# Block-wise norms, a split value product around the turn, weight splits behind gated units, and first taps on ScalarE, in a two-layer hybrid trunk

### What does this kernel compute?

```python
def rms_norm(x, g):
    return x * lax.rsqrt(jnp.mean(x * x, axis=-1, keepdims=True) + EPS) * g

def pool_mixer(h, w_grp, b_grp, scale):      # trailing means over 2, 4, 8, 16 tokens, minus the token
    y = jnp.einsum("bsgc,gcd->bsgd", pooled, w_grp) + b_grp
    return y.reshape(B, S, D) * scale

def conv_module(h, ...):
    a = h @ pw1_w + pw1_b
    u = a[..., :D] * jax.nn.sigmoid(a[..., D:])
    v = depthwise_conv(u, dw_w) + dw_b       # causal, 31 taps
    v = jax.nn.silu(layer_norm(v, ln_g, ln_b))
    return v @ pw2_w + pw2_b

def reference(x, mem, ...):
    mem_n = rms_norm(mem, mem_norm_g)
    for i in range(2):
        hn = rms_norm(x, mix_pre_g[i])
        y = pool_mixer(hn, ...) if i == 0 else conv_module(hn, ...)
        x = x + rms_norm(y, mix_post_g[i])
        y = mem_cross_attention(rms_norm(x, xa_pre_g[i]), mem_n, ...)
        x = x + rms_norm(y, xa_post_g[i])
        hn = rms_norm(x, ffn_pre_g[i])
        y = swiglu(hn, ...) if i == 0 else moe_swiglu(hn, ...)
        x = x + rms_norm(y, ffn_post_g[i])
    return x
```

### Which lines change?

The square, the inverse root and the residual are waited for block by block, each block with semaphores of its own; the last unit of a product finishes block 0 first and signals it (`s_first`). In the two mixers the bias (and scale) of a block moves into the loop of `add_to_residual`. The inputs of the mixers are scaled by VectorE (`scaled_rows`) and transposed, instead of multiplied with a diagonal. The second half of the values stands around the turn of the attention's input. The second mixer's square stands ahead of the key pair's copy. In the convolution the weight splits stand behind the gated unit and stop at the first value unit; the first tap of chunks 0 to 4 is done by ScalarE.

```diff
@@ add_to_residual (VectorE)
                 dve.wait_ge(s_row[row_index % ROW_SLOTS], 16 * (row_index // ROW_SLOTS + 1))
-                for b in (1, 0):
-                    if b == 0:
-                        dve.wait_ge(s_sq, NB * i + 1)
+                for b in range(NB):
+                    if first is not None:
+                        dve.wait_ge(*((s_first, first) if b == 0 else (s_used, used)))
+                    if made is None:
+                        dve.wait_ge(s_sq[b], i + 1)
+                    else:
+                        made(b)
                     nc.vector.tensor_tensor(t[:, b, :], src[:, b, :], row[:, row_index % ROW_SLOTS, :], ALU.mult
-                                            ).then_inc(s_t, 1)
-                root_inverse(name)
-                dve.wait_ge(s_t, NB * k + NB)
-                for b in range(NB):
+                                            ).then_inc(s_t[b], 1)
+                    dve.wait_ge(s_t[b], k + 1)
+                    dve.wait_ge(s_inv[b], i + 1)
                     nc.vector.scalar_tensor_tensor(out=res[:, b, :], in0=t[:, b, :], scalar=stat[:, 2, i, b:b + 1],
...
@@ first mixer (VectorE); the second mixer has conv_rows(b) likewise
             ahead(U["pool"] + SPLIT)
-            dve.wait_ge(s_used, U["pool"] + 1)
             for r in (1, 2):
                 dve.wait_ge(s_row[r], 16)
-            for b in range(NB):
+
+            def pool_rows(b):
                 nc.vector.tensor_tensor(tok_b[:, b, :], y_tok[:, b, :], row[:, 1, :], ALU.add).then_inc(s_pb, 1)
                 dve.wait_ge(s_pb, 2 * b + 1)
                 nc.vector.tensor_tensor(tok_b[:, b, :], tok_b[:, b, :], row[:, 2, :], ALU.mult).then_inc(s_pb, 1)
-            dve.wait_ge(s_pb, 2 * NB)
-            add_to_residual("post_mix0", tok_b, 3, tok_c)
+                dve.wait_ge(s_pb, 2 * b + 2)
+
+            add_to_residual("post_mix0", tok_b, 3, tok_c, made=pool_rows, first=FIRST["post_mix0"], used=U["pool"] + 1)
@@ input of the second mixer (VectorE)
-            root_inverse("mix1")
-            norm_diagonal("mix1", 0)
+            scaled_rows("mix1", tok_b)
+            chunks_rest("mix1", "mix1", 0)
             ahead(U["pw1"] + SPLIT)
-            chunks_rest("mix1", "mix1")
@@ GpSimd
-            root_inverse("post_ffn0")
-            pool.wait_ge(s_t, 3 * NB)
+            for b in range(NB):
+                block_root_inverse("post_ffn0", b)
+                block_root_inverse("mix1", b)
...
             load_row(8)
-            root_inverse("mix1")
             scale_keys(1, 6, NC)
@@ ScalarE
-            statistics("post_ffn0", y_tok, tok_b, banks=True)
+            statistics("post_ffn0", y_tok, tok_b, first=FIRST["post_ffn0"], used=U["k1d"])
+            statistics("mix1", res, tok_b, "ffn0")
             ahead(U["k1d"] + SPLIT)
             key_pair_out("k1d", 6, 4)
+            chunks_out("mix1", "mix1", 0)
             ahead(U["pw1"] + SPLIT)
-            statistics("mix1", res, tok_b, "ffn0")
-            chunks_out("mix1", "mix1")
...
             for c in range(NC):
-                ahead(U["pw1"] + c + 1 + SPLIT)
                 act.wait_ge(s_used, U["pw1"] + c + 1)
...
+                if 1 <= c <= PE_CHUNKS[0]:
+                    act.wait_ge(s_u, c)
+                    nc.scalar.activation(chan_b[:, c - 1, :], conv_u[:, c - 1, 0:S], ACT.Identity, scale=gain("dw_w", c - 1),
+                                         bias=gain("dw_b", c - 1)).then_inc(s_tap, 1)
+                ahead(min(U["pw1"] + c + 1 + SPLIT, U["v1a"] + 1))
@@ convolution (VectorE)
             for c in range(NC):
-                ahead(U["pw1"] + c + 1 + SPLIT)
                 gated_unit(c)
+                ahead(min(U["pw1"] + c + 1 + SPLIT, U["v1a"] + 1))
                 if c >= 2:
                     taps(TAPS_PW1)
...
-            ahead(U["pw2"] + 2)
+            ahead(U["pw2"] + 1)
@@ attention (TensorE)
+                half_values(U[f"v{layer}b"], 6, x_high, x_low, (0,))
                 turn(f"xa{layer}", res, 0)
-                pe.wait_ge(s_vc, 4 * (layer + 1))
-                chan_product(U[f"q{layer}"], s_qc, NC * layer, f"xa{layer}", None, high, low)
+                half_values(U[f"v{layer}b"], 6, x_high, x_low, (1,))
+                chan_product(U[f"q{layer}"], s_qc, NC * layer, f"xa{layer}", None, high, low, 4 * (layer + 1))
@@ convolution (TensorE)
-            pe.wait_ge(s_u, NC)
             for i in range(TAPS * len(PE_CHUNKS)):
                 n, j = i // TAPS, i % TAPS
+                if j == 0:
+                    pe.wait_ge(s_u, (NC - 1, NC, NC)[n])
```

More of the change, by code:

```diff
@@ L96 @@
 TURN = {n: i for i, n in enumerate(("mem", "mix0", "xa0", "ffn0", "mem_again", "mix1", "xa1", "ffn1"))}
-XN = {n: i for i, n in enumerate(("mem", "mix0", "mix1"))}
+XS = {n: i for i, n in enumerate(("mix0", "mix1"))}
 XT = {n: i for i, n in enumerate(("mem", "pooled", "xa0", "o0", "ffn0", "mem_again", "mix1", "z", "xa1", "o1", "ffn1",
@@ L100 @@
 RES = {n: i for i, n in enumerate(("mix0", "xa0", "ffn0", "mix1", "xa1"))}
+BEFORE = {"xa0": "post_mix0", "ffn0": "post_xa0", "mix1": "post_ffn0", "xa1": "post_mix1"}
+FIRST = {n: i + 1 for i, n in enumerate(("post_mix0", "post_xa0", "post_ffn0", "post_mix1", "post_xa1"))}
 POST = {n: i for i, n in enumerate(("post_mix0", "post_xa0", "post_ffn0", "post_mix1", "post_xa1", "post_ffn1"))}
@@ L402, in root_inverse, with block_root_inverse @@
             def root_inverse(name):
[L404 to L407, removed]
+                for b in range(NB):
+                    block_root_inverse(name, b)
+            def block_root_inverse(name, b):
+                i, o = STAT[name], slice(b, b + 1)
+                pool.wait_ge(s_sq[b], i + 1)
+                nc.gpsimd.tensor_scalar(stat[:, 1, i, o], stat[:, 0, i, o], 1.0 / D, EPS, ALU.mult, ALU.add).then_inc(s_mean[b], 1)
+                pool.wait_ge(s_mean[b], i + 1)
                 pool.wait_ge(s_mh, 1)
-                nc.gpsimd.tensor_tensor(stat[:, 2, i, :], stat[:, 1, i, :], minus_half[:, :], ALU.pow).then_inc(s_inv, 1)
+                nc.gpsimd.tensor_tensor(stat[:, 2, i, o], stat[:, 1, i, o], minus_half[:, o], ALU.pow).then_inc(s_inv[b], 1)
             root_inverse("mem")
@@ L433, in _ @@
             root_inverse("post_xa0")
-            pool.wait_ge(s_t, 2 * NB)
+            for b in range(NB):
+                pool.wait_ge(s_t[b], 2)
             load_row(7)
@@ L437, in _ @@
             scale_keys(1, 0, 6)
-            root_inverse("post_ffn0")
-            pool.wait_ge(s_t, 3 * NB)
+            for b in range(NB):
+                block_root_inverse("post_ffn0", b)
+                block_root_inverse("mix1", b)
+            for b in range(NB):
+                pool.wait_ge(s_t[b], 3)
             load_row(8)
-            root_inverse("mix1")
             scale_keys(1, 6, NC)
+            root_inverse("post_mix1")
             pool.wait_ge(s_p2, NB)
             load_row(9)
-            root_inverse("post_mix1")
             root_inverse("xa1")
@@ L541, in ahead, with statistics @@
                     at[0] += 1
-            def statistics(name, src, junk, updated=None, made=None, banks=False):
+            def statistics(name, src, junk, updated=None, made=None, first=None, used=None, blocks=range(NB)):
                 i = STAT[name]
-                for b in range(NB):
+                for b in blocks:
                     if updated is not None:
-                        act.wait_ge(s_res, NB * RES[updated] + b + 1)
+                        act.wait_ge(s_res[b], RES[updated] + 1)
                     if made is not None:
                         act.wait_ge(made[0], made[1] * (b + 1))
-                    if banks and b == 1:
-                        act.wait_ge(s_t, NB * POST[name] + 1)
+                    if first is not None:
+                        act.wait_ge(*((s_first, first) if b == 0 else (s_used, used)))
                     nc.scalar.activation(junk[:, b, :], src[:, b, :], ACT.Square,
-                                         accum_out=stat[:, 0, i, b:b + 1]).then_inc(s_sq, 1)
+                                         accum_out=stat[:, 0, i, b:b + 1]).then_inc(s_sq[b], 1)
             def chunks_out(turn, gain_name, bank0=4, high=xth, chunks=range(NC)):
@@ L610, in attention @@
                 ahead(U[f"o{layer}"] + 3 + SPLIT)
-                act.wait_ge(s_used, U[f"o{layer}"] + 4)
-                statistics(f"post_xa{layer}", y_tok, tok_b, banks=True)
+                statistics(f"post_xa{layer}", y_tok, tok_b, first=FIRST[f"post_xa{layer}"], used=U[f"o{layer}"] + 4)
                 ahead(U[f"o{layer}"] + 4 + SPLIT)
@@ L646, in _ @@
             ahead(U["v0b"] + SPLIT)
-            half_values_out("v0b", 1, 6)
             attention(0)
@@ L654, in _ @@
             statistics("ffn0", res, tok_b, "xa0")
-            act.wait_ge(s_inv, STAT["ffn0"] + 1)
+            for b in range(NB):
+                act.wait_ge(s_inv[b], STAT["ffn0"] + 1)
```

(73 more changed lines are left out.)

70 lines of the change are left out of this document (37 added, 33 removed).

### Where does the old version spend its time?

The page is one execution under the profiler, slowest core; times in us unless marked ns, Lnnn a source line. Parts: engine busy times, 40 slices in busy tenths (PEclk is TensorE's granted clock), DMA queues, the critical chain, the costliest instruction groups (busy, mean ns, idle before and its releaser), DMA issues.

```text
span 1627.9 us, 22055 instructions
## 1 busy us (share of the span) xinstructions
PE 1572.6 (97%) x7712; PEld 1325.2 (81%) x7712; DVE 1287.1 (79%) x1499; ACT 1087.4 (67%) x1409; POOL 82.3 (5%) x106
## 2 busy tenths in 40 slices
PE   7999999998989997999999999999999999999997
PEld 7898888887988886888888888888888888888885
DVE  6846444545698655799999999999999998998997
ACT  6645434445566654778777777778778777777774
POOL 1501000000000000003000000000000000000200
PEclk9999999999999998999999999999999999999999
DMA  9544454554420345697999999999999999999993
GB/s 380 189 147 169 181 185 180 209 201 166 156 104 27 142 155 233 255 377 260 376 382 372 385 372 367 386 376 375 377 377 374 376 374 380 371 381 376 393 396 130
DMA packets 66588, 464.51 MB, mean 285 GB/s; under 512 B 7376, under 2 KB 7520, under 8 KB 12384
## 3 DMA queue, kind: packets, MB, share of 16 engines
q1 hardware_dynamic: 62160, 447.98, 71.6%
q0 software_dynamic: 4096, 14.69, 2.3%
q10 hardware_dynamic: 272, 1.05, 0.2%
HBM read 457.91 MB, written 5.78 MB: 285 GB/s over the span
## 4 chain that ended last, share of the span: by engine, by line
PE 58%; issue 31%; DVE 6%; POOL 2%; ACT 1%; DMA 1%; POOLq 0%; DVEq 0%; ACTq 0%
PE ps L315 56%; DVE buf_b L1093 3%; PE ps L1484 1%; DVE w_lo L299 1%; POOL buf_k L420 1%; PE ps L1602 0%; POOL stat L409 0%; DMA buf_b<-mem 0%; PE ps L1311 0%; DMA row<-rows 0%; POOL stat L406 0%; PE ps L1593 0%; DVE res L883 0%; DVE buf_b L961 0%; PE ps L1550 0%
## 5 line engine op out<-in xcount | busy, mean ns | idle before, releaser
L299 DVE TENSOR_TENSOR w_lo<-raw,w_hi 128x1024 fp32r<-128x1024 f32 x838 | 982.5, 1222 | 196.0 <-ACT w_hi L292 195.2
L292 ACT ACTIVATE w_hi<-raw 128x1024 fp32r<-128x1024 f32 x838 | 842.5, 1056 | 325.7 <-PE ps L315 319.2
L315 PE MATMUL ps<-w_hi,xt_hi 128*128 128x512 f32 x1552 | 614.1, 396 | 2.4 <-DVE xt_lo L1121 1.8
L315 PE MATMUL ps<-w_lo,xt_hi 128*128 128x512 f32 x1552 | 605.9, 390 | 0.0
L315 PE MATMUL ps<-w_hi,xt_lo 128*128 128x512 f32 x1552 | 604.2, 389 | 0.0
L315 PEld LDWEIGHTS ps<-w_hi,xt_hi 128*128 128x128 f32 x1552 | 291.4, 188 | 67.7 <-issue 5.6
L315 PEld LDWEIGHTS ps<-w_lo,xt_hi 128*128 128x128 f32 x1552 | 291.3, 188 | 62.3
L315 PEld LDWEIGHTS ps<-w_hi,xt_lo 128*128 128x128 f32 x1552 | 291.7, 188 | 58.1
L315 PE MATMUL ps<-w_hi,hn_hi 128*128 128x512 f32 (+1 forms) x304 | 117.3, 386 | 3.1 <-DVE hn_lo L865 1.7
L315 PE MATMUL ps<-w_lo,hn_hi 128*128 128x512 f32 (+1 forms) x304 | 116.6, 384 | 0.0
L315 PE MATMUL ps<-w_hi,hn_lo 128*128 128x512 f32 (+1 forms) x304 | 116.6, 384 | 0.0
(11 more groups left out here) (227 smaller groups left out, 1048.7 us busy)
## 6 DMA issues: line engine op xcount, KB each, us to landing
raw<-stream SPq DMA_DIRECT2D x419, 1024.0 KB, 6.8
row<-rows POOLq DMA_DIRECT2D x10, 512.0 KB, 4.2
y_rows<-buf_b POOLq DMA_DIRECT2D x7, 512.0 KB, 6.6
buf_b<-mem SPq DMA_DIRECT2D x2, 1024.0 KB, 6.0
res<-x SPq DMA_DIRECT2D x1, 1024.0 KB, 12.9
buf_a<-stream SPq DMA_DIRECT2D x1, 1024.0 KB, 6.9
buf_v<-stream SPq DMA_DIRECT2D x1, 1024.0 KB, 8.9
buf_b<-stream SPq DMA_DIRECT2D x1, 1024.0 KB, 4.7
```

The source lines that it names most:

```text
L292: nc.scalar.activation(w_hi[:, r % SPLIT, o], source(u, early)[:, o], ACT.Copy).then_inc(s_hi, 1)
L299: ins = nc.vector.tensor_tensor(w_lo[:, r % SPLIT, o], source(u, early)[:, o], w_hi[:, r % SPLIT, o].bitcast(F32), ALU.subtract)
L315: mm = nc.tensor.matmul(out_ap, lhs, rhs, start=start and i == 0, stop=stop and i == 2)
```

### How long did it take before?

| | |
|---|---|
| time, median of 3 runs | 1629.1 us (1629.07 to 1629.88) |
| the profiled execution's own time | 1629.74 us |
| its span in the trace | 1627.9 us |
| TensorE busy | 1572.6 us (97%) |
| VectorE busy | 1287.1 us (79%) |
| ScalarE busy | 1087.4 us (67%) |
| GpSimd busy | 82.3 us (5%) |
| experts, 600 to 1600 us: TensorE busy, matmuls | 988.80 us, 4500 |
| 400 to 420 us: TensorE busy, granted clock | 12.77 us, 0.83 |
| 460 to 480 us: TensorE busy, granted clock | 15.51 us, 0.83 |
| 60 to 80 us: TensorE busy, granted clock | 17.26 us, 0.91 |

### What did the forecast say?

The prediction took TensorE (97% busy) to set the pace almost everywhere, so only its idle stretches counted, and in the convolution VectorE's taps. 14 us lost and 14 gained gave no change, 1630 us, range 1621 to 1638.

### What happened to the run time?

Run time stayed within half a per cent, down by 0.16%.

The changed kernel takes 1626.65 us (median of 19 runs, 1625.47 to 1629.61) against 1629.1 us (19 runs, 1627.92 to 1630.68): a ratio of 0.9984, 95% interval 0.9978 to 0.9991, so it is faster by 2.5 us, within 0.2%.

A forecast was written before the change was run, and what follows sets the result against it.

The forecast's parts named there:

- the loss of the first mixer: First mixer: bias and scale now wait for the gain row, so queries start some 13 us later, 14 with a clock drop.
- the gain of the second mixer: Ahead of the second mixer: the 6.6 us wait for the diagonal falls mostly away, gaining 4 to 5 us.
- The convolution module: Convolution: the 4.5 us gated-unit wait goes as two splits move behind it, five taps go to ScalarE; 6 us gained.
- the turn ahead of the experts: Turn of the input ahead of the experts: comes about 3 us sooner.
- The way named for the other side, 1638 us: Cold TensorE runs second value half and part of the queries at half clock, second mixer keeps its wait; slower, chance 0.30.

### Why was the prediction wrong?

The prediction said no change, 1630 us, out of 14 us lost and 14 us gained. The kernel took 1626.65 us against 1629.1, ratio 0.9984 (0.9978 to 0.9991). The time lies in the range of 1621 to 1638 and within 0.2% of before, but it moved, and down. Each large place of gain or loss was named rightly; what failed is the sum, by the sizes of its terms. The step that failed most is the loss of the first mixer, put at 14 us and measured at 9.8; next is the gain of the second mixer, put at 4 to 5 us and measured at 7.8. The convolution module and the turn ahead of the experts erred the other way, by 2.0 and 2.4 us, and stages that the sum did not name gave 1.5. That the sum came within 4 us of the profiled pair is thus partly luck: errors of both signs met in it.

The main cause of the measured outcome: what the second mixer and the convolution module gained (7.8 and 4.0 us in the profiled executions) is larger than what the first mixer lost (the scores of layer 0, that is the first matmuls of queries with keys, start 9.8 us later). Most of that loss is one wait in the wrong place. With the bias and scale of both blocks put back ahead of the wait for the gain row, and everything else of the change kept, the kernel took 1619.97 us, ratio 0.9942 to before, and these scores started 8.6 us sooner. With that wait left where it is and the gain row loaded early instead, ahead of GpSimd's scaling of the keys, it took 1621.1 us, ratio 0.9944, and the scores started 7.1 us sooner.

- **The first mixer, predicted 14 us lost: the mechanism was right, the term too large.** The wait for the gain row was moved ahead of the bias and scale, which do not read the row. VectorE stood idle 7.22 us with its input ready, and the two blocks then ran one behind the other. Block 1's residual was done at 76.94 us instead of 71.33, where about 79 was forecast. The queries started 11.4 us later (85.89 instead of 74.53), where 13 was forecast, and the scores 9.8 us later, where 14 was. There were two errors of size. The row landed 1.2 us sooner (65.11 instead of 66.35), and the chain behind it was shorter by nearly a microsecond (11.8 us to the end of block 1's residual). And the old order had also lost clock in this place (granted 0.66 from 75 to 80 us, a mean of its two levels, 0.50 and 1.00), so its queries took 24.6 us to the scores and the new ones, at full clock, 23.0. The Trainium skill says on the page "PSUM — Partial Sum Buffer", section "Engine vs sequencer instructions", that the queues of ScalarE, VectorE and GpSimd are strictly first in, first out. The trace agrees: the additions had all their data at about 58 us and started at 65.11, behind a wait that was not theirs.
- **The second mixer, predicted 4 to 5 us gained, measured 7.8.** This is the term that was too small. The prediction took 4 to 5 us off a wait of 6.6 us of TensorE ahead of the turn of the mixer's input, since GpSimd's order of the roots would leave the rest. Little was left there: a root of one block takes 0.19 and 0.55 us, the scaling of a block's rows 0.75 us, and the first turn started 0.43 us behind the key product, so 6.2 us of the wait went. The other 1.6 us, which stood in no term, lie between the start of the turn and the convolution module's first product (4.69 us instead of 6.29). With the squares put back behind the key pair's copy and splits, and the roots in the old order, 6.1 of the 7.8 us were gone. With the turn put back to products with a diagonal and the new order kept, nothing changed: 23.68 us from the turn of the memory, the last landmark ahead of this mixer, to that first product either way. So 6.1 us are the order on ScalarE and GpSimd; where the other 1.7 come from stays open.
- **The convolution, predicted 6 us, measured 4.0.** The profiled execution of the change lost time here to a fallen clock. The same stage with the same instructions took 92.28 us there and 91.06 us in the kernel with bias and scale put back, whose clock had not fallen, so 5.2 us at full clock. With the weight splits put back ahead of the gated units the stage took 94.65 us, at full clock too: 3.6 us are the splits, and the other 1.6 fit the five taps moved to ScalarE. The mechanism was in part wrong. The prediction counted TensorE's wait of 4.5 us for the last gated unit as going with the splits. With the splits put back that wait was still gone, as TensorE now waits for the gated units chunk by chunk, and yet the stage was longer: its end is set by the taps on VectorE, which start behind the last gated unit, 50.56 us behind the stage's first product in that kernel and 46.97 in the one with bias and scale put back.
- **The turn ahead of the experts, predicted 3 us, measured 2.3, of which 1.7 were lost again in the router.** One long wait of 4.89 us had become three shorter ones (1.13, 1.56 and 2.06 us), and the router's products then ran at a granted clock of 0.60 (631 to 635 us) and 0.54 (635 to 639), mostly its lower level of 1.2 GHz, with 0.41 us for a matmul. Before, they ran at full clock from 638.53 on, with 0.28 us.
- **The way named for the other side, 1638 us, did not come.** TensorE did run the first part of the second value half at half clock (matmuls every 0.43 us from 79.2 to 82.2, every 0.23 after that), but the queries ran at full clock, and the second mixer's wait did go.

### What carries over to other kernels?

When work is made block by block, look at where each wait now stands: VectorE ran its instructions in order here, so a wait that is put ahead of a loop holds up everything in it, also what does not need it. Sort the body by what each step reads, and let the wait stand ahead of the first reader: here that was worth 7 to 9 us in its stage, more than twice what the whole change brought. And when gains and losses of a change nearly cancel, the forecast is the error of its terms; take each from the durations in the rows, stage by stage, before adding. A wait counts as a gain only on the engine that sets the stage's end: in the convolution TensorE's wait of 4.5 us stayed gone when the splits were put back, and the stage still took 3.6 us longer.

### What did the runs show of the hardware?

Short waits can cost TensorE's clock, and not each time. The turn into the convolution module has the same three waits of TensorE (0.43 or 0.44, 1.12 and 1.38 us) in five profiled kernels. In the kernel after, the granted clock fell to 0.60 in the 4 us right behind them, a mean of its two levels (0.50 is 1.2 GHz, 1.00 is 2.4 GHz). It fell to 0.61 and then 0.54 in a kernel with bias and scale put back ahead of the wait for the gain row and, besides, both halves of the value unit ahead of the turn. In the other three it stayed at 1.00: with bias and scale put back alone, with the gain row loaded early, and with the convolution's weight splits put back. The windows of 4 us (columns: busy us and count of TensorE, weight loads, VectorE, ScalarE and GpSimd, then granted clock, DMA share, GB/s), first of the kernel after, then of the one with bias and scale put back:

```profile
412.00:416.00 4.00, 2.22 (x17) 1.71 (x16) 1.17 (x2) 4.00 (x9) 2.47 (x5) 1.00 0.10 36
416.00:420.00 4.00, 2.84 (x13) 2.88 (x14) 3.87 (x9) 4.00 (x9) 0.58 (x1) 0.60 0.30 95
```

```profile
403.00:407.00 4.00, 2.44 (x21) 1.99 (x19) 1.62 (x3) 3.77 (x7) 2.02 (x4) 1.00 0.05 7
407.00:411.00 4.00, 2.62 (x22) 2.39 (x20) 3.42 (x9) 4.00 (x10) 1.03 (x2) 1.00 0.36 124
```

The stage behind it took 92.28 and 91.06 us, 91.05 us with the gain row loaded early, and 93.62 us with the value unit whole. The Trainium skill, page "TensorE: Matmul & The Clock Gate", section "What's actually happening", says that TensorE's clock is gated between 1.2 and 2.4 GHz by how busy the engine has been, and that the number of slow matmuls varies from run to run for the same kernel. The traces agree: TensorE's clock stood at 0.60 in one and at 1.00 in another behind the same waits, though in kernels that differ in an earlier stage. The times of this stage with the same instructions thus spread over 2.6 us (91.05 to 93.62) from one profiled execution to the next.
